# A gated state-space layer: the gate and norm of a group's scan are moved beside the projections of the group after next

## The diff under test

`g2`, `g3` and `g4` leave the stream of the scan and become a stream of their own, `gated(g)`. For groups 2, 3, 4, 6 and 7 the side stream is the gate and norm of two groups back and then the scan of the group before; in group 5 the gate and norm of group 3 lie beside the `xs` projection alone. The output projection's first half is emitted after the `xs` unit of group 5 in place of before it, and the weights lie in memory in that order. Groups 6 and 7 close as shown: the gate and norm of group 6 follow its scan during group 7, and those of group 7 follow its scan during the second half of the output projection. The ratios change as the diff shows. No engine's code for a step is changed. The two that the streams meet in are:

```diff
--- before.py
+++ after.py
@@ -86,12 +86,12 @@
             full("so", k, w, lambda I, o=o: _slab(I["ssm_out_w_2"][0][r:r + 128 * k], ar(o, o + w)))
 
     for g in range(8):
-        if g == 5:
-            ssm_out(0, 8)
         for key, cols in [("xs", ar(2048 + 256 * g, 2304 + 256 * g)),
                           ("bc", np.concatenate([ar(4096 + 128 * g, 4224 + 128 * g), ar(5120 + 128 * g, 5248 + 128 * g)])),
                           ("z", ar(256 * g, 256 * g + 256))]:
             full(key, 8, 256, lambda I, c=cols: _slab(I["ssm_in_w_2"][0], c))
+            if g == 5 and key == "xs":
+                ssm_out(0, 8)
             if g == 0 and key == "bc":
                 full("dt", 8, 128, lambda I: _slab(_pad(I["ssm_in_w_2"][0], 6272), ar(6144, 6272)))
     ssm_out(1024, 6)
@@ -1178,24 +1178,19 @@
                 emit("g0", g, c)
                 yield
                 emit("g1", g, c)
-                if c < 3:
-                    return
-                yield
-                emit("g2", g)
-                yield
-                emit("g3", g)
-                yield
-                emit("g4", g)
-
-            for _ in range(2):
-                yield
+
             chunks = [chunk(c) for c in range(4)]
             for c in range(5):
                 for i in (c, c - 1):
                     if 0 <= i < 4:
                         next(chunks[i], None)
                         yield
-            yield from chunks[3]
+
+        def gated(g):
+
+            for kind in ("g2", "g3", "g4"):
+                emit(kind, g)
+                yield
 
         token_turn("f", group_in(0), 8)
         for g in range(1, 8):
@@ -1206,12 +1201,15 @@
                 emit("dc0")
                 emit("dc1")
                 group_end(0)
-            if g == 5:
-                weave(chain(*(project("so", 2, 8, 0) for _ in range(4)), main), scans(g - 1), 0.6)
+                weave(main, chain((0 for _ in range(2)), scans(0)), 1.3)
+            elif g == 5:
+                weave(project("xs", 2, 8, 5), gated(3), 1.0)
+                weave(chain(*(project("so", 2, 8, 0) for _ in range(4)), project("bc", 2, 8, 5), project("z", 2, 8, 5)),
+                      scans(4), 0.5)
             else:
-                weave(main, scans(g - 1), 1.2)
+                weave(main, chain(gated(g - 2), scans(g - 1), *([gated(g - 1)] if g == 7 else [])), 1.3 if g == 7 else 1.0)
             group_end(g)
-        weave(chain(*(project("so", 2, 6, 1) for _ in range(4))), scans(7), 1.9)
+        weave(chain(*(project("so", 2, 6, 1) for _ in range(4))), chain((0 for _ in range(2)), scans(7), gated(7)), 1.9)
 
 
         between(half_out("so", 1, 8, 2), [rms_norm("r1", j) for j in range(2)] + [1.6], half_in(("cq", "cq")))
```

## What the kernel has to compute

```python
proj = u @ in_w                      # z, xs, B, C and dt
xbc = silu(causal_depthwise_conv(xbc, conv_w, conv_b))
y = ssd_chunked(xs * dt[..., None], a, b_in, c_out)      # the scan
y = y + d_skip[:, None] * xs
g = y * silu(z)                                          # the gate
gg = g.reshape(shp[:-1] + (8, 256))                      # a norm by group
gg = gg * rsqrt(mean(gg * gg, axis=-1) + 1e-6)
y = gg.reshape(shp) * norm_w
return y @ out_w
```

## Baseline

| | before |
|---|---|
| time, median of 3 runs | 1806.31 us |
| profiled execution, own time | 1812.59 us |
| its span | 1810.8 us |
| TensorE (PE) busy | 1735.4 us (96%) |
| PE weight loads busy | 1399.3 us (77%) |
| VectorE (DVE) busy | 889.0 us (49%) |
| ScalarE (ACT) busy | 769.8 us (43%) |
| GpSimd (POOL) busy | 666.6 us (37%) |
| PE's share of the chain that ended last | 82% |

### Profiler output for the unedited kernel

The page is one execution under the profiler, slowest core; times in us unless marked ns, Lnnn a source line. Parts: engine busy times, 40 slices in busy tenths (PEclk is TensorE's granted clock), DMA queues, the critical chain, the costliest instruction groups (busy, mean ns, idle before and its releaser), DMA issues.

```text
span 1810.8 us, 23031 instructions
## 1 busy us (share of the span) xinstructions
PE 1735.4 (96%) x9056; PEld 1399.3 (77%) x9056; DVE 889.0 (49%) x1773; ACT 769.8 (43%) x1315; POOL 666.6 (37%) x547
## 2 busy tenths in 40 slices
PE   8998799999999999998988999999999999999998
PEld 8876567977988888887866777777778778787876
DVE  7458963533542222225655664356553454545455
ACT  5545543442542323213444455245443453434443
POOL 4635122222255454441333444444441232323330
PEclk9999799999999999998989999999999999999999
DMA  8422001122132222321221112221221211212201
GB/s 321 157 87 85 9 1 47 47 70 70 48 116 94 93 93 93 109 90 47 71 70 47 54 64 94 70 74 52 85 72 60 72 49 49 83 60 83 82 1 47
DMA packets 25812, 136.49 MB, mean 75 GB/s; under 512 B 2623, under 2 KB 7999, under 8 KB 12008
## 3 DMA queue, kind: packets, MB, share of 16 engines
q1 hardware_dynamic: 25704, 135.02, 21.8%
HBM read 132.88 MB, written 2.12 MB: 75 GB/s over the span
## 4 chain that ended last, share of the span: by engine, by line
PE 82%; DVE 9%; ACT 7%; issue 2%; DMA 0%; POOL 0%; SPq 0%; DVEq 0%; ACTq 0%
PE ps L1377 79%; PE ps L1381 3%; ACT whi L1849 1%; ACT tmp L1849 1%; DVE mx L2274 1%; ACT L1849 1%; ACT ESG L1849 1%; DVE tmp L2271 1%; DVE LG L2271 1%; DVE GY L2271 1%; DVE XL L2327 0%; ACT ECG L1849 0%; ACT ZS L1849 0%; DVE SCB L2487 0%; DVE XL L2333 0%
## 5 line engine op out<-in xcount | busy, mean ns | idle before, releaser
L2758 POOL TENSOR_TENSOR wlo<-raw,whi 128x512 fp32r<-128x512 f32 (+1 forms) x462 | 590.3, 1310 | 947.2 <-ACT whi L1849 947.2
L1377 PE MATMUL ps<-XH,whi 128*128 128x512 f32 (+1 forms) x1144 | 302.5, 384 | 9.3 <-ACT XH L1849 9.2
L1849 ACT ACTIVATE whi<-raw 128x2048 fp32r<-128x2048 f32 (+4 forms) x135 | 231.3, 1718 | 169.0 <-PE ps L1377 165.2
L1377 PE MATMUL ps<-XL,whi 128*128 128x512 f32 (+1 forms) x1144 | 281.4, 368 | 0.0
L1377 PE MATMUL ps<-XH,wlo 128*128 128x512 f32 (+1 forms) x1144 | 280.9, 368 | 0.0
L1377 PEld LDWEIGHTS ps<-XH,whi 128*128 128x128 f32 x1144 | 201.4, 191 | 55.2 <-issue 10.3
L1377 PEld LDWEIGHTS ps<-XL,whi 128*128 128x128 f32 x1144 | 204.0, 191 | 36.3
L1377 PEld LDWEIGHTS ps<-XH,wlo 128*128 128x128 f32 x1144 | 203.7, 190 | 35.4
L2363 DVE TENSOR_TENSOR R<-ps,R 128x512 f32<-128x512 f32 (+1 forms) x128 | 79.9, 624 | 259.4 <-PE ps L1377 258.5
L1377 PE MATMUL ps<-BH,whi 128*128 128x512 f32 (+1 forms) x480 | 131.7, 390 | 1.9 <-ACT BH L1849 1.9
L1377 PE MATMUL ps<-BL,whi 128*128 128x512 f32 (+1 forms) x480 | 125.1, 376 | 0.6 <-DVE BL L2686 0.6
(11 more groups left out here) (308 smaller groups left out, 2772.0 us busy)
## 6 DMA issues: line engine op xcount, KB each, us to landing
raw<-wall SPq DMA_DIRECT2D x107, 1024.0 KB, 4.7
raw<-wall SPq DMA_DIRECT2D x11, 512.0 KB, 3.5
raw<-wall SPq DMA_DIRECT2D x8, 576.0 KB, 3.6
raw<-wall SPq DMA_DIRECT2D x4, 768.0 KB, 4.1
BFL<-scr SPq DMA_DIRECT2D x2, 1024.0 KB, 7.6
outT<-R SPq DMA_DIRECT2D x16, 128.0 KB, 1.8
MEM<-memT SPq DMA_DIRECT2D x2, 512.0 KB, 5.0
XTA<-x SPq DMA_DIRECT2D x2, 512.0 KB, 9.5
```

Source lines behind the costliest of these rows:

```text
L1377: return nc.tensor.matmul(o_, l, r_, start=start, stop=stop, skip_group_check=True)
L1849: return nc.scalar.activation(o_, i_, func, bias=bias, scale=scale)
L2758: tt(wlo[u % NSPL][:, c], raw[u % NRAW][:, c], f32(whi[u % NSPL][:, c]), ALU.subtract).then_inc(S("g_lo"), 1)
```

## On the chip

The edit cost 1.9% of the run time.

The changed kernel takes 1843.38 us, the median of 4 runs (1841.34 to 1843.76), against 1806.87 us (1805.7 to 1808.22) for the kernel before: a ratio of 1.0191, 95% interval 1.0175 to 1.0208, or 36.5 us more. The profiled execution took 1843.32 us; that of the kernel before took 1812.59 us, 5.7 us above its median, so the two profiles lie only 30.7 us apart.

What follows compares the result with a forecast made beforehand. The prediction took TensorE in the state-space stage to bound the kernel: plus 30 us of new waits, less 7.6 and 2.8, plus 7 for the clock, about 27, shaded by 1 us, gave 1832 us, range 1816 to 1845.

Steps and rivals of the forecast that it cites:

- the wait for the gate's last Silu ends: TensorE in the state-space stage: its largest wait, for the last Silu of a group's gate, ends; 7.6 us off in six groups.
- group 0's squares no longer come late: Norm of group 0 on TensorE: it no longer runs dry behind the projections, ending its wait for squares; 2.8 us off.
- the slow mean there, which was to go: Group 0's norm on TensorE: the mean's matmuls at the lower clock, 3.66 us against 1.88 elsewhere, would go.
- Six new waits of 5 us: TensorE at step g3, six groups: squares queue on ScalarE behind the just-ended group's gate; 5 us each, plus 30.
- The lower clock: TensorE behind each new wait: the clock falls, about 1.8 us each; six new, less about two that go, plus 7.
- the scan steps, laid further apart: Scan steps now laid further apart: the sum of about 27 us is shaded down by 1 us.
- The sum of 26 us: Whole kernel: about 27 us from waits and clock, shaded by 1 us, for a forecast of 1832 us.
- The strongest way to the other side: ScalarE reaches the squares in time; only gains 7.6 + 2.8 + 3.6 remain, 1792 us; faster by over 0.2%: chance 0.10.

## Review

### Why the prediction was right, and where its sizes were off

The forecast was 1832 us, 26 us more than before; the kernel took 1843.38. The main cause: the older group's gate and norm was emitted ahead of the younger group's scan but behind the younger group's gate. ScalarE plays its list in order, so the squares that TensorE needed two projection parts into a group stood behind six Silu between two table loads, and TensorE waited 4.9 us in each of six groups, 29.6 us in all. With the step that makes the squares put ahead of that group's decays and gate, and TensorE's order untouched, the time fell from 1843.38 to 1816.36 us; with three of the six, to 1830.6, the middle. With the gate put back behind its scan and only the moved output projection left, it was 1807.55, the time of before. The Trainium skill, Trainium Architecture — The Big Picture, "Inside one NeuronCore", says that each engine has its own instruction stream and that they synchronize only through semaphores; the trace agrees, with a square whose input was ready at 961.0 us and which ran at 965.77.

Point by point:

- That the wait for the gate's last Silu ends (7.6 us) and that group 0's squares no longer come late (2.8 us): the first held, with 0.2 us left. The second held only as counted: the old wait is gone, but group 0's squares are late again as one of the six new waits, and the slow mean there, which was to go, took 3.75 us where it had taken 3.66.
- Six new waits of 5 us: held, 4.86 and five times 4.95. The derivation by the end of the table load plus one square holds line by line: in the changed kernel the table load behind the gate runs from 964.48 to 965.76, the first square stands behind it, and the mean starts at 966.55.
- The lower clock, 1.8 us behind each wait and 7 us net: too small. From the start of the mean's matmuls to that of the second row of matmuls behind them, 2.64 us in the kernel before where nothing waits (1053.35 to 1055.99), the six places took 5.25, 4.69, 4.24, 5.26, 5.10 and 4.42 us: 13.1 us more, 2.2 each. The two slow places of the kernel before, which are gone or counted among the six, cost 2.3 and 1.3 us (956.81 to 960.40 where 1.32 is usual, and 974.56 to 977.37 where 1.48 is). So the term is 9.5 us, not 7. It was read from the mean's own matmuls, and the clock stayed low into the projection behind them.
- That the scan steps, laid further apart, save 1 us: did not hold. The waits for the scan's states (3.0 us) went, but waits for the decays (2.7 us), for XDE, an operand of the scan that GpSimd makes (1.0 us), and for the squares of group 6 (1.2 us) came.
- The sum of 26 us: 10.5 us too small against the medians. Between the same two steps of TensorE, the start of the scan's step sizes and the first mean of the next layer's norm, the profiled kernels took 432.45 us (908.33 to 1340.78) and 465.89 us (906.62 to 1372.51), 33.4 us more. The waits that differ between the two went from 13.4 to 34.7 us, 21.3 more where the prediction had 19.6; with 9.5 us of clock that is 30.8. The other 2.6 us were not traced. The 3 us between 33.4 and the 36.5 us of the medians point, though no run shows it, to the one profiled execution of the kernel before, which took 1812.59 us: in the kernel with the gate put back, profiled at 1806.63 us, the same stretch took 429.35 us (908.08 to 1337.43), 36.5 less than in the changed kernel.
- The strongest way to the other side, that ScalarE reaches the squares in time once the old gate has left the end of the group: it did not. The gate does end earlier, but by little: from the first projection matmul of the next group to the end of the table load behind the gate it took 10.5 us in the kernel before (1059.97 to 1070.48) and 9.8 us in the changed kernel (955.94 to 965.76), and TensorE is ready for the mean after 5.8 us (at 961.7).

What the prediction did not see is that the same meeting waits on VectorE. With the mean two parts later the waits for the squares went in five groups, and the time stayed at 1843.09 us: TensorE waited 20.8 us for the scan's decays instead, and the older gate's last step stood ahead of them on VectorE. With the squares first and that last step put behind the first scan step, the time was 1804.17 us, 12.2 us less than with the squares first alone and 2.4 us under the median of the kernel before (a ratio of 0.9978, interval 0.9965 to 0.9991). So the change can pay a little; where the older work stands in each engine's list decides.

### What to carry to other kernels

When work is put off to a later stage, look at each engine's list, not only at the busiest engine's: deferred work that is emitted behind a burst of newer work waits for that burst, and deferred work emitted ahead of newer work delays it. A wait found on one engine should be mended where its input is made; moving the waiting step later may only hand the wait to the next meeting. Price an idle gap of TensorE with the slower matmuls behind it, here 2.2 us on 4.9, and count on the next wait to take some of the gain back, here from about 7 us to 4.5 us for each.

### What the runs showed that was not expected

A lower clock can be free for as long as TensorE would wait anyway. In the kernel before, TensorE ran from 960.40 us at the full clock (granted 1.00) and then waited 3.66 us for the gate, taking up the scan at 974.56, 14.16 us after the decays' first matmul. In the kernel with the gate put back, the same steps began at 958.36 us, ran at the lower clock until about 967 (granted 0.50 from 958.4 to 966.5), had no wait, and reached the scan at 972.57, after 14.21 us, 0.2 us behind the gate's last Silu. Slow matmuls and a wait changed places. Behind its wait the kernel before was the dearer one: its clock fell there (granted 0.50 from 974.5 to 977 us), and from the first scan step to the second row of projection matmuls behind it took 2.8 us where the other kernel took 1.5.

The same instruction of VectorE took very different times: BL<-GY,BH, two of 128x512, took 1.35 us in the kernel with the squares first, while GpSimd was idle, and 3.45 us in the one with the mean later, while GpSimd was making the weights' low halves from 973.18 to 980.10 us. The two go together in these traces; whether the one causes the other was not tried.
